# Norms in column halves, a stage's first weight unit split into a buffer of its own, the last store and the S5 input scaling in halves

**Trace summary.** One profiled execution on the slowest core, in us unless ns is written; L12 is line 12 of the kernel. 1 busy time (PEld: TensorE's weight loads), 2 busy tenths in 40 slices (PEclk: granted clock), 3 DMA queues, 4 the chain that ended last, 5 costly groups with the idle time before them and its releaser, 6 DMA issues.

```text
span 1004.7 us, 17039 instructions
## 1 busy us (share of the span) xinstructions
PE 977.4 (97%) x6948; PEld 876.8 (87%) x6948; DVE 618.6 (62%) x636; ACT 490.9 (49%) x643; POOL 314.2 (31%) x321
## 2 busy tenths in 40 slices
PE   8999999999999999999999999999989999999997
PEld 6987789999988778788889999987969889999885
DVE  4899666677754555565575555545686575555544
ACT  6765464444443456545463443434466464344332
POOL 6670457898899316761010000000100010000000
PEclk9999799999999999999999999999999999999999
DMA  9842046777667745545455655556964646556441
GB/s 335 267 139 71 1 132 213 228 220 224 221 228 240 236 159 185 168 126 169 153 182 168 190 185 170 200 181 224 404 226 132 204 131 199 174 175 200 168 167 42
DMA packets 130994, 186.79 MB, mean 186 GB/s; under 512 B 4736, under 2 KB 103552, under 8 KB 130432
## 3 DMA queue, kind: packets, MB, share of 16 engines
q1 hardware_dynamic: 106944, 158.54, 48.4%
q10 hardware_dynamic: 24000, 27.54, 8.1%
HBM read 174.54 MB, written 15.73 MB: 189 GB/s over the span
## 4 chain that ended last, share of the span: by engine, by line
PE 83%; DVE 9%; ACT 3%; DMA 2%; issue 2%; ACTq 0%; POOL 0%; DVEq 0%; POOLq 0%
PE ps L407 14%; PE ps L409 14%; PE ps L408 14%; PE ps L458 7%; PE ps L460 7%; PE ps L462 7%; PE ps L428 4%; PE ps L430 4%; PE ps L429 4%; DVE cacc L2073 2%; DMA wraw<-in_s_w_glu 2%; ACT whi L361 2%; DVE wlo L367 2%; PE ps L836 1%; PE ps L855 1%
## 5 line engine op out<-in xcount | busy, mean ns | idle before, releaser
L367 DVE TENSOR_TENSOR wlo<-wraw,whi 128x2048 fp32r<-128x2048 f32 x143 | 343.0, 2398 | 236.5 <-ACT whi L361 236.4
L361 ACT ACTIVATE whi<-wraw 128x2048 fp32r<-128x2048 f32 x143 | 273.8, 1915 | 375.1 <-PE ps L409 219.6
L407 PE MATMUL ps<-actH,whi 128*128 128x256 f32 x1232 | 351.4, 285 | 1.2 <-DVE actL L580 1.0
L409 PE MATMUL ps<-actH,wlo 128*128 128x256 f32 x1232 | 348.6, 283 | 0.0
L408 PE MATMUL ps<-actL,whi 128*128 128x256 f32 x1232 | 348.6, 283 | 0.0
L407 PEld LDWEIGHTS ps<-actH,whi 128*128 128x128 f32 x1232 | 236.3, 192 | 4.4 <-issue 3.8
L408 PEld LDWEIGHTS ps<-actL,whi 128*128 128x128 f32 x1232 | 236.4, 192 | 0.1
L409 PEld LDWEIGHTS ps<-actH,wlo 128*128 128x128 f32 x1232 | 236.4, 192 | 0.0
L609 POOL TENSOR_SCALAR rs<-ss 128x1 f32<-128x1 f32 (+2 forms) x16 | 4.1, 254 | 504.2 <-ACT nat L595 466.6
L458 PE MATMUL ps<-whi,gH 128*128 128x512 f32 x264 | 82.0, 392 | 0.0
L460 PE MATMUL ps<-wlo,gH 128*128 128x512 f32 x264 | 81.4, 389 | 0.0
(11 more groups left out here) (359 smaller groups left out, 1302.7 us busy)
## 6 DMA issues: line engine op xcount, KB each, us to landing
wraw<-in_ffn_w_gate SPq DMA_DIRECT2D x22, 1024.0 KB, 5.3
wraw<-in_ffn_w_up SPq DMA_DIRECT2D x22, 1024.0 KB, 5.3
wraw<-in_ffn_w_down SPq DMA_DIRECT2D x22, 1024.0 KB, 4.9
wraw<-in_fox_w_in SPq DMA_DIRECT2D x16, 1024.0 KB, 5.4
wraw<-in_w_gate SPq DMA_DIRECT2D x11, 1024.0 KB, 5.3
wraw<-in_w_up SPq DMA_DIRECT2D x11, 1024.0 KB, 5.4
wraw<-in_w_down SPq DMA_DIRECT2D x11, 1024.0 KB, 5.0
wraw<-in_w_in SPq DMA_DIRECT2D x9, 1024.0 KB, 10.4
```

The source lines that it names most:

```text
L361: act.activation(self.whi[:, n0 % RING, :], self.wraw[:, n0 % RAW, :], ACT.Copy).then_inc(self.hi_done, 1)
L367: dve.tensor_tensor(self.wlo[:, n0 % RING, :], self.wraw[:, n0 % RAW, :], self.whi[:, n0 % RING, :].bitcast(F32), ALU.subtract).then_inc(s ...
L407: pe.matmul(out, wh, self.actH[:, k, :], start=(i == 0), stop=False)
L409: last = pe.matmul(out, wl, self.actH[:, k, :], start=False, stop=(i == KT - 1))
```

**Starting point.**

| what | value |
|---|---|
| median of 3 runs | 1005.47 us (1004.68 to 1005.94) |
| the profiled execution's own time | 1006.39 us |
| its span | 1004.7 us |
| granted TensorE clock, mean | 0.993 |
| TensorE busy | 977.4 us, 97% |
| VectorE busy | 618.6 us, 62% |
| ScalarE busy | 490.9 us, 49% |
| GpSimd busy | 314.2 us, 31% |
| chain that ended last | PE 83%, DVE 9%, ACT 3%, DMA 2%, issue 2% |

**Computes.**

```python
def rmsnorm(x, gain):
    xf = x.astype(jnp.float32)
    y = xf * lax.rsqrt(jnp.mean(xf * xf, axis=-1, keepdims=True) + EPS)
    return (y * gain.astype(jnp.float32)).astype(x.dtype)

def swiglu(h, w_gate, w_up, w_down):
    return (jax.nn.silu(h @ w_gate) * (h @ w_up)) @ w_down

def s5_mixer(h, w_in, ...):
    u = (h @ w_in).astype(f32)
    ...
    y = y + d_skip.astype(f32) * u
    y = jax.nn.gelu(y).astype(h.dtype)
    y = y * jax.nn.sigmoid(y @ w_glu)
    return y @ w_out

def second_block(x, ...):
    for i in range(DEPTH_2):                      # 2 layers
        j = i // N_MIXERS
        h = rmsnorm(x, mix_pre_gain[i])
        if i % N_MIXERS == 0:
            m = fox_mixer(h, ...)
        else:
            m = s5_mixer(h, ...)
        x = x + rmsnorm(m, mix_post_gain[i])
        h = rmsnorm(x, ffn_pre_gain[i])
        x = x + rmsnorm(swiglu(h, ffn_w_gate[i], ffn_w_up[i], ffn_w_down[i]), ffn_post_gain[i])
    return x
```

**Patch.** Stages f2, s and f3 get their first unit split into places of its own: the high half into whi3, which lies where Uall is, and the low half over the raw slot itself; that slot is then reloaded when the unit has been used, and the split waits for no ring slot. In the last unit of an output product the second row's two column halves are finished one after the other. ScalarE squares and VectorE norms in pieces of 512 columns, in the order 1, 0, 2, then row 0's additions, then 3 and row 1's additions; GpSimd adds the two partial sums. Splits of each stage's second unit move behind the turn on ScalarE. The last row is stored in two halves from two queues. The S5 input is scaled in two halves of 256 tokens' columns each, with a semaphore for each, and the low halves of the S5 output follow by two steps and not three. The loader unrolls one more round of its loop.

```diff
+        self.wrawlow = at("wrawlow", [P, RAW, UNIT], F32R, self.where["wraw"])
+        self.whi3 = at("whi3", [P, UNIT], F32R, self.where["Uall"])
+        self.apart = (self.first["f2.up"], self.first["s"], self.first["f3.up"])
...
+    def high_of(self, n):
+        return self.whi3[:] if n in self.apart else self.whi[:, n % RING, :]
+
+    def low_of(self, n):
+
+        return self.wrawlow[:, n % RAW, :] if n in self.apart else self.wlo[:, n % RING, :]
...
-            sp.wait_ge(self.lo_done, n - RAW + 1)
+            sp.wait_ge(self.used if n0 - RAW in self.apart else self.lo_done, n - RAW + 1)
...
-        if n0 >= RING:
+        if n0 >= RING and n0 not in self.apart:
             act.wait_ge(self.used, n - RING + 1)
-        act.activation(self.whi[:, n0 % RING, :], self.wraw[:, n0 % RAW, :], ACT.Copy).then_inc(self.hi_done, 1)
+        act.activation(self.high_of(n0), self.wraw[:, n0 % RAW, :], ACT.Copy).then_inc(self.hi_done, 1)
...
-        dve.tensor_tensor(self.wlo[:, n0 % RING, :], self.wraw[:, n0 % RAW, :],
-                          self.whi[:, n0 % RING, :].bitcast(F32), ALU.subtract).then_inc(self.lo_done, 1)
+        dve.tensor_tensor(self.low_of(n0), self.wraw[:, n0 % RAW, :],
+                          self.high_of(n0).bitcast(F32), ALU.subtract).then_inc(self.lo_done, 1)
...
-        s = n0 % RING
+        high, low = self.high_of(n0), self.low_of(n0)
...
-                wh, wl = self.whi[:, s, c:c + P], self.wlo[:, s, c:c + P]
+                wh, wl = high[:, c:c + P], low[:, c:c + P]
...
+        if second is not None:
+            order = order[0:2]
...
+            for c in range(2):
+                out = self.ps[:, base + 2 + c, :]
+                for k in range(2):
+                    h, l = xh[:, k0 + k, P:2 * P], xl[:, k0 + k, P:2 * P]
+                    hi, lo = (t[:, s, k * 1024 + c * 512:k * 1024 + (c + 1) * 512] for t in (self.whi, self.wlo))
+                    pe.matmul(out, h, hi, start=(k0 + k == 0), stop=False)
+                    pe.matmul(out, h, lo, start=False, stop=False)
+                    last = pe.matmul(out, l, hi, start=False, stop=(k0 + k == kn - 1))
+                if c == 0:
+                    last.then_inc(self.sem(second), 1)
...
-        for r in range(RT):
-            act.wait_ge(*(self.past(first, 1) if r == 0 else (self.used, used)))
-            act.activation(self.nat[:, r, :].rearrange("p (a b) -> p a b", a=2), self.acc_row(base, r), ACT.Square,
-                           scale=self.rx[:, r:r + 1] if st[:2] == "pf" else 1.0,
-                           accum_out=self.ss[:, r:r + 1]).then_inc(self.sem(st + "_squares"), 1)
+        for i in range(2 * RT):
+            r = i // 2
+            if st[:2] == "pf" and i == 0:
+                act.wait_ge(*self.past(st + "_scale", 1))
+            act.wait_ge(*(self.past(first, 1), self.past(st + "_normed", 1), self.past(first[:2] + "_second", 1),
+                          (self.used, used))[i])
+            if i > 1:
+                act.wait_ge(*self.past(st + "_squares", i - 1))
+            act.activation((self.sg, self.prod)[i % 2][:], self.ps[:, base + i, :], ACT.Square,
+                           scale=self.rx[:, 8 + r:9 + r] if st[:2] == "pf" else D ** -0.5,
+                           accum_out=self.ss[:, i:i + 1]).then_inc(self.sem(st + "_squares"), 1)
...
+    def pool_post_rstd(self, pool, st):
+
+        if st[:2] == "pf":
+            pool.tensor_scalar(self.rx[:, 8:8 + RT], self.rx[:, 0:RT], D ** -0.5, None, ALU.mult)\
+                .then_inc(self.sem(st + "_scale"), 1)
+        for r in range(RT):
+            half, rs = self.ss[:, 8 + r:9 + r], self.rs[:, r:r + 1]
+            pool.wait_ge(*self.past(st + "_squares", 2 * r + 1))
+            pool.tensor_scalar(half, self.ss[:, 2 * r:2 * r + 1], EPS, None, ALU.add)\
+                .then_inc(self.sem(st + "_first_var"), 1)
+            pool.wait_ge(*self.past(st + "_first_var", r + 1))
+            pool.wait_ge(*self.past(st + "_squares", 2 * r + 2))
+            pool.tensor_tensor(rs, self.ss[:, 2 * r + 1:2 * r + 2], half, ALU.add)\
+                .then_inc(self.sem(st + "_var"), 1)
+            pool.wait_ge(*self.past(st + "_var", r + 1))
+            pool.tensor_tensor(rs, rs, self.mhalf[:, 0:1], ALU.pow).then_inc(self.sem(st + "_rstd"), 1)
...
-    def dve_postnorm(self, dve, st, base, gain, gain_ready, gain_value):
+    def dve_postnorm(self, dve, st, base, gain, gain_ready, gain_value, first):
+
+        def norm(i):
+            h = slice(512 * (i % 2), 512 * (i % 2) + 512)
+            t, acc, g = self.nat[:, i // 2, h], self.ps[:, base + i, :], gain[:, h]
+            if st[:2] == "pf":
+                j = dve.scalar_tensor_tensor(t, acc, self.rx[:, i // 2:i // 2 + 1], g, ALU.mult, ALU.mult)
+            else:
+                j = dve.tensor_tensor(t, acc, g, ALU.mult)
+            j.then_inc(self.sem(st + "_normed"), 1)
 
         dve.wait_ge(*self.past(gain_ready, gain_value))
-        g = gain[:].rearrange("p (a b) -> p a b", a=2)
-        for r in range(RT):
-            dve.wait_ge(*self.past(st + "_squares", r + 1))
-            t = self.nat[:, r, :].rearrange("p (a b) -> p a b", a=2)
-            if st[:2] == "pf":
-                i = dve.scalar_tensor_tensor(t, self.acc_row(base, r), self.rx[:, r:r + 1], g, ALU.mult, ALU.mult)
-            else:
-                i = dve.tensor_tensor(t, self.acc_row(base, r), g, ALU.mult)
-            i.then_inc(self.sem(st + "_normed"), 1)
-            dve.wait_ge(*self.past(st + "_normed", r + 1))
-            dve.wait_ge(*self.past(st + "_rstd", r + 1))
-            for c in range(2):
-                h = slice(512 * c, 512 * c + 512)
-                dve.scalar_tensor_tensor(self.x[:, r, h], self.nat[:, r, h], self.rs[:, r:r + 1], self.x[:, r, h],
-                                         ALU.mult, ALU.add).then_inc(self.sem(st + "_x_ready"), 1)
+        dve.wait_ge(*self.past(first, 1))
+        norm(1)
+        dve.wait_ge(*self.past(st + "_squares", 1))
+        norm(0)
+        dve.wait_ge(*self.past(st + "_squares", 3))
+        norm(2)
+        dve.wait_ge(*self.past(st + "_normed", 2))
+        dve.wait_ge(*self.past(st + "_rstd", 1))
+        self.dve_post_add(dve, st, 0)
+        dve.wait_ge(*self.past(st + "_squares", 4))
+        norm(3)
+        dve.wait_ge(*self.past(st + "_rstd", 2))
+        dve.wait_ge(*self.past(st + "_normed", 4))
+        self.dve_post_add(dve, st, 1)
+
+    def dve_post_add(self, dve, st, r):
+
+        for c in range(2):
+            h = slice(512 * c, 512 * c + 512)
+            dve.scalar_tensor_tensor(self.x[:, r, h], self.nat[:, r, h], self.rs[:, r:r + 1], self.x[:, r, h],
+                                     ALU.mult, ALU.add).then_inc(self.sem(st + "_x_ready"), 1)
...
+            at_end = i == FT // 2 - 1
+            self.mm_k_pair(pe, n + i, base, self.gH, self.gL, 2 * i, FT, first=st + "_first" if at_end else None,
+                           second=st + "_second" if at_end and st != "f1" else None)
...
-            for r in range(RT):
-                sp.wait_ge(*m.past("pf1_x_ready", 2 * r + 2))
-                sp.dma_start(out[0, r * P:(r + 1) * P, :], m.x[:, r, :]).then_inc(sem("stored"), 16)
-            sp.wait_ge(*m.past("stored", 16 * RT))
+            sp.wait_ge(*m.past("pf1_x_ready", 2))
+            sp.dma_start(out[0, 0:P, :], m.x[:, 0, :]).then_inc(sem("stored"), 16)
+            sp.wait_ge(*m.past("pf1_x_ready", 3))
+            sp.dma_start(out[0, P:2 * P, 0:512], m.x[:, 1, 0:512]).then_inc(sem("stored"), 16)
+            sp.wait_ge(*m.past("stored", 16 * 2))
+            sp.wait_ge(*m.past("last_stored", 16))
...
-            pe.wait_ge(*m.past("ut", 4))
             for h in range(2):
+                pe.wait_ge(*m.past(f"ut{h}", 4))
...
-            m.split_high(act, n + 5)
-            act.wait_ge(*m.past("pm0_normed", RT))
+            act.wait_ge(*m.past("pm0_normed", 2 * RT))
             act.dma_start(m.gb[0][:], io["mix_post_gain_2"][1:2, :].to_broadcast([P, D])).then_inc(sem("gain0_in"), 16)
             m.act_turn(act, "f2", (0, 1, 2, 3, 6, 7), gain=FFNPRE)
+            m.split_high(act, n + 5)
             m.act_pre_squares(act, "f2", "pm0_x_ready")
...
             m.act_post_squares(act, "pf0", 0, "f2_first", n)
-            m.split_high(act, n + 1)
+            act.wait_ge(*m.past("pf0_squares", 2 * RT))
             act.dma_start(m.RTab[:], m.Rd).then_inc(sem("r_in"), 16)
             act.dma_start(m.OTab[:], m.Od).then_inc(sem("o_in"), 16)
-            act.wait_ge(*m.past("pf0_normed", 2))
+            act.wait_ge(*m.past("pf0_normed", 2 * RT))
             act.dma_start(m.gb[1][:], io["ffn_post_gain_2"][1:2, :].to_broadcast([P, D])).then_inc(sem("gain1_in"), 16)
             m.act_turn(act, "s", (4, 5, 6, 7, 2, 3), gain=MIXPRE + 8)
+            m.split_high(act, n + 1)
...
+            m.act_turn(act, "f3", (0, 1, 2, 3, 6, 7), gain=FFNPRE + 8)
             m.split_high(act, n + 5)
```

(57 more changed lines are left out.)

**Outcome.** About level: a run takes 0.32% more time than it did.

The changed kernel takes 1008.7 us (median of 7 runs, 1007.86 to 1010.06) against 1005.47 us before (median of 7, 1004.42 to 1005.94). The ratio is 1.0032, with a 95% interval of 1.0023 to 1.0041: it is slower by 3.2 us. The profiled execution took 1009.3 us, with a span of 1007.6 us and a granted clock of 0.994. TensorE is busy 978.5 us (before 977.4), about the same, so most of the added time is waiting.

A forecast was written before the change was run, and what follows sets the result against it. TensorE is busy 97% of the span, so only waits at stage borders, the S5 front and the tail can move the time. Sum: 1005.5 - 2.1 + 2.1, no change, 1005.5 us; range 1003 to 1008.

The forecast's parts named there:

- Where the load lands and when its split ends: S5 front: first gate unit's load lands after the tables, near 727; its VectorE split and the scaling put near 731.5.
- The size of the S5 loss: S5 front: the chain starts some 2 us later, entered as 2.1 us lost, with 0.6 back from halving the scaling.
- Contention by the tables: S5 front: a gate unit issued early landed in 5.4 us, its successor behind 8 MB of table loads took 20.14 us.
- The strongest way to slower: S5: second gate unit's late split holds the second table half back, another 2.5 us, 1008 us; slower overall had chance 0.28.
- The borders into f2 and f3: Stage borders: half norms and additions fill VectorE from 503.99, last addition ends near 510.2 at f2; 0.5 us saved at each.
- The end: Kernel tail: additions end about 0.3 us sooner, and the last store, halved on two queues, lands 0.6 us sooner.
- The S5 output lows: S5 output: letting the low halves lag by two steps gains 0.2 us.

**Why the prediction was wrong.**

The prediction was no change, 1005.5 us, as the sum of 2.1 us gained at the borders, at the end and in the S5 output, and 2.1 us lost in the S5 front. The kernel took 1008.7 us, above the range's end of 1008.

The main cause of the outcome is the one that the prediction named. The first weight unit of the S5 input product leaves its low half in its raw slot, so the first S5 gate unit can be loaded only when that unit has been used, at 710.0 and not near 698. It then stands behind what is left of 8 MB of table loads (the second table lands near 723.4) and lands 17.7 us after its issue. VectorE must split it ahead of the last S5 input scaling, and the S5 chain starts late. This part of the change alone, made in the kernel before, took 1009.87 us (ratio 1.0047, 1.0030 to 1.0064); the change without this part took 1005.76 us (ratio 1.0003, 0.9994 to 1.0013).

Step by step:

- **Where the load lands and when its split ends.** Forecast: near 727 and 731.5. Measured: 727.7 and 731.95. This held within 0.7 us.
- **The size of the S5 loss, the step that failed.** The prediction said that the S5 chain starts some 2 us later, and put 2.1 us into the sum. Its own numbers gave more: a scaling that began at 728.09 would begin at 731.5, 3.4 us later, and with 0.6 us back from the halved scaling 2.8 us remain. With 2.8 in place of 2.1 the sum is 1006.2 us, so this rounding down made the loss cancel the gain, and it explains a part of the miss only. Measured, the transposes began 3.32 us later (732.53 against 729.21), and behind the chunk products the chain was 4.35 us late. From the first square at this border to the first S5 output sum the kernel lost 4.37 us, so the term of 2.1 us in the sum was half of what it should have been.
- **What was left out of that term: the clock.** TensorE had nothing to do for 4.6 us, the granted clock then fell, to a mean of 0.63 between 734 and 737 us (a mixture of 2.4 and 1.2 GHz; before it was 1.00), and the 16 transposes took 3.43 us, not 1.97. With TensorE kept busy by idle products they took 1.97 us again, the S5 front up to the first output sum was 1.2 us shorter, and the kernel took 1007.8 us (ratio 1.0020, 1.0009 to 1.0031, which overlaps that of the changed kernel, 1.0023 to 1.0041). So the cost of the clock in the S5 front is shown; how much of it is in the kernel's time is not. The Trainium skill, TensorE: Matmul & The Clock Gate, section "HAM oscillation — how this bites in real kernels", describes such a fall behind a wait for a DMA; the traces of the changed kernel and of this part alone, with TensorE idle for 4.6 and 4.7 us, agree with it.
- **Contention by the tables, and not the late issue itself.** With the second 4 MB table issued behind the spread of the scales, near 717, the same late-issued gate unit landed in time, and the kernel took 1003.9 us (ratio 0.9982, 0.9973 to 0.9992). So the cause is the meeting of the two loads. The prediction took this from one load of 5.4 us and one of 20.1 us, and it held.
- **The strongest way to slower, 1008 us.** It said that the second gate unit's late split holds the second table half back (half of a further table, which is loaded into the raw slots). This did not happen, though the number is near the measured one. That half, a load of 2 MB, was issued at 738.91 and not at 734.13, landed 7.8 us later, near 746.7, and was first used at 750.84; the chain was 4.35 us late at the first rotation and no more than that at the first output sum.
- **The borders into f2 and f3, 0.5 us each.** The norms gave 0.49 us at f2 and 0.51 at f3 up to the first turned tile or product. The size was right, but not by the stated reason, that the pieces fill VectorE from the complete first row on: four half norms of 0.65 and two pairs of additions of 1.41 us from 503.99 would end at 509.4 and not at the forecast 510.2. Measured it was 510.36: the first norm began at 504.19, and VectorE sat idle for 0.68 us until ScalarE's third square. But 0.27 to 0.28 us were given back at once: the second unit's split now stands behind the turn on ScalarE, its low half ends at 517.42 and not 516.42, while TensorE is through the first unit sooner. TensorE's timeline in the changed kernel shows the gap: these two products start 0.29 us apart, and products in a row start 0.12 apart:

```profile
517.19 0.28 PE L421 MATMUL ps<-actH,wrawlow 128*128 128x256 f32 x1
517.48 0.39 PE L419 MATMUL ps<-actH,whi 128*128 128x256 f32 x1
```

  So each border kept about 0.2 us. That the order of the splits is the reason is read from the traces; putting it back wasn't tried.
- **The end.** Forecast: 0.3 us from the norms and 0.6 from the store. Measured: 0.17 (the additions end 6.52 us behind the first square, before 6.69) and about 0.5 (2.6 us from there to the end of the span, before 3.1).
- **The S5 output lows, 0.2 us.** From the first output sum to the first gate sigmoid the changed kernel needs 10.76 us, before 11.38: 0.62 gained. With the lows as before and only the first S5 unit apart it was 11.13, so 0.35 to 0.6 us of it can be put down to the lows.

The gains add up to about 1.7 us (0.2 and 0.2 at the borders, 0.7 at the end, 0.6 in the S5 output), where 2.1 were forecast, and the S5 front lost 4.4 us, where 2.1 were forecast. With 0.26 us of small drifts in other stretches that gives the 2.9 us by which the spans differ; the medians differ by 3.2. The gains rest on one trace of each kernel. With the first S5 unit put back they did not show in the time (1005.76 against 1005.62 us), and with the second table issued later the kernel was 1.7 us faster than the one before.

**What to carry to other kernels.**

- When a buffer is held longer, ask which load waits for it, and what else is in the DMA engines at the new time of issue. Here a unit held 12 us longer moved a 1 MB load from ahead of 8 MB of tables to behind what was left of them, from 5.4 us to 17.7.
- Look at the packet sizes of two loads that meet. Here the one with packets of 31 KB moved 3.31 MB while the one with packets of 1 KB moved 0.11 MB. Issue the urgent one first, or split the big one: with 4 MB of the tables moved back by 17 us the same kernel went from slower by 0.3% to faster by 0.2%.
- Add up the numbers of a delay to the end of its chain, and add what an idle TensorE costs behind it: here 1.2 us in the S5 front, on top of 3.1 us for the wait.

**What the runs showed of the hardware.**

- In 8 us with both queues busy the weight queue and the table queue got 107 packets each, but 0.11 and 3.31 MB. The turns are equal in packets and 1 to 30 in bytes.
- Behind an idle stretch of TensorE of 4.6 us the 16 transposes of 128x128 took 3.43 us and, behind one of 4.7 us, 3.41 us; without the idle stretch they took 1.97 us. Behind idle stretches of 1.2 and 0.7 us they also took 1.97 us, and the granted clock stayed at 1.00.
- Halving an operation cost little: a norm of 128x1024 took 1.22 us and two of 128x512 1.34 us; a square of 128x1024 with its accumulator read took 1.1 us (1.03 and 0.19, overlapped), and two halves 1.48 us (504.12 to 505.60), with a wait between them.
